# A final RMSNorm shared out over ScalarE, GpSimd and VectorE

## Chip, cores and metric

The kernel runs on one core of one Trainium2 chip. The metric is the device time of one execution in microseconds (us). Times below are those of the kernel before: the median of three runs, and one execution with the hardware profiler.

## The reference, cut to what matters

The model has two layers over 512 tokens of 1024 features. A layer is a token mixer (RWKV-7 in layer 0, a convolution module in layer 1) and a mixture of 32 gated experts, each with an RMSNorm ahead and a residual. The change touches only what stands behind the second mixture: the last RMSNorm, with weight row `final_g`.

```python
def rms_norm(x, g):
    xf = x.astype(jnp.float32)
    y = xf * lax.rsqrt(jnp.mean(xf * xf, axis=-1, keepdims=True) + RMS_EPS)
    return (y * g.astype(jnp.float32)).astype(x.dtype)
...
        h = h + hierarchical_moe(hn, ...)
    return rms_norm(h, final_g)
```

## The kernel before, in words

All is fp32. The residual stream h lies in SBUF as four tiles of 128 tokens x 1024 features (TT = 4). Each engine has its own program, written out by hand, and semaphores set the order between them; inside an engine instructions run in the order of the program. The programs are put together at the end of the kernel, in the blocks `block.sync`, `block.gpsimd`, `block.scalar`, `block.vector` and `block.tensor`.

**End of the second expert stage.** Each engine runs this stage in a loop over rounds (one round here). An expert's results go back to DRAM by indirect DMAs that GpSimd issues (L896). The last two experts' are added by TensorE instead: per tile t, `add_residual` (L1005) puts h into two banks of PSUM and `add_last` (L1012) adds the experts' rows by a product with weighted one-hot rows. Each tile's last product raises the semaphore `last_added`. VectorE then adds what comes back from DRAM (`big`, tile `back`) in `combine`: for tiles 1 to 3 first L1156 with one input in PSUM, written `h<-big,psum`, then L1156 with both in SBUF, written `h<-big,h`. Each raises `h_step`.

GpSimd's part of the loop ends with a wait for the last of `last_added` and a release of two buffers:

```python
pool.wait_ge(m.last_added.sem, TT * r + (m.last_added.before + TT))   # L919
pool.sem_inc(m.y_free, ADDED_BY_PE)
```

The profile puts this wait at L920. The loop's counter and branch stand at L878. Behind the loop GpSimd had nothing left to do.

**The final norm.** ScalarE (`act_final`) loads its table of functions and then does `act_norm_root` for each tile: wait for the tile's last `h_step`, square it and sum along the row (L518), logarithm of the mean (L522), exponential of -0.5 times that (L524), which is the reciprocal root. VectorE (`dve_final`) waits for each tile's root and does one scalar_tensor_tensor (L2681): h times the root, one number for each token, times the weight row. Its inputs h and `g_row` both lie in SBUF. SP (L2738) waits tile by tile for the product and stores it, 512 KB, to the output; then it waits for all four stores. The engines meet at L108, the end of the block.

The norms ahead of the expert stages use the same `act_norm_root` followed by `act_norm_rows` (L531), in which ScalarE multiplies h by the root in a copy.

Of the kernel before, what the change touches and what calls it, by code (L numbers as in the profile page):

```python
# [10 lines left out]
TT = T // P  # L11
# [87 lines left out]
def bass_hybrid_rwkv7_conformer_hmoe(nc, a, out):  # L99
# [4 lines left out]
    ALU = mybir.AluOpType  # L104
    ACT = mybir.ActivationFunctionType
    AX = mybir.AxisListType
    ctx = ExitStack()
    with ctx:  # L108
# [3 lines left out]
        def sem(name):  # L112
            return ctx.enter_context(nc.semaphore(name))
# [3 lines left out]
        h = h_place[:].rearrange("p (t d) -> p t d", d=D)  # L117
# [61 lines left out]
        def norm_turns(stage):  # L179

            return (Turn(norm_squares, TT * stage),
                    Turn(norm_rstd_step, sum(RSTD_STEPS[:stage])),
                    Turn(norm_hn_ready, TT * ((stage + 1) // 2)), Turn(norm_hnT_in_psum, TT * stage),
                    Turn(norm_hnT_ready, 2 * TT * stage))
# [176 lines left out]
        def sp_moe_params(m, sp):  # L361
            i = m.layer
            with nc.allow_non_contiguous_dma("small router tables"):
                sp.dma_start(m.g_col, a["norm2_g"][i].rearrange("(p c) -> p c", c=C)).then_inc(m.params_in.sem, 16)
                sp.dma_start(m.w_route[:, :, N_EXP:],
                             a["moe_w_group"][i].rearrange("(p c) g -> p c g", p=P)).then_inc(m.params_in.sem, 16)
                sp.dma_start(m.w_route[:, :, 0:N_EXP],
                             a["moe_w_expert"][i].rearrange("(p c) g -> p c g", p=P)).then_inc(m.params_in.sem, 16)
                sp.dma_start(m.b_route[:, N_EXP:],
                             a["moe_b_group"][i:i + 1, :].broadcast_to([P, N_GRP])).then_inc(m.params_in.sem, 16)  # L370
                sp.dma_start(m.b_route[:, 0:N_EXP],
                             a["moe_b_expert"][i:i + 1, :].broadcast_to([P, N_EXP])).then_inc(m.params_in.sem, 16)
# [36 lines left out]
        def sp_load_up(m, sp, e):  # L409

            n, j = m.layer * N_EXP + e, e % RING
            if e == LAST:
                sp_load_half(m, sp, e, 0, m.last_in)
                sp_load_half(m, sp, e, 1, m.up_in[j])
            elif in_halves(e):
                for half in range(2):
                    sp_load_half(m, sp, e, half, m.up_in[j])
            else:
                sp.dma_start(m.up[j], a["moe_w_gate_up"][n]).then_inc(m.up_in[j], 16)

        def sp_load_down(m, sp, e):

            n, j = m.layer * N_EXP + e, e % DOWN_RING
            sp.dma_start(m.down[j], a["moe_w_down"][n]).then_inc(m.down_in[j], 16)  # L424
# [28 lines left out]
        def sp_load_both(m, sp, e):  # L453
            sp_load_up(m, sp, e)
            sp_load_down(m, sp, e)
# [55 lines left out]
        def summed(m, rounds, t):  # L511

            return H_STEPS * rounds + 1 + max(n for n in range(H_STEPS) if SUMS[n][0] == t)

        def act_norm_root(m, act, rounds, t):

            act.wait_ge(moe[m.after].h_step, summed(moe[m.after], rounds, t))
            nc.scalar.activation(big[:, last_region:last_region + D], h[:, t, :], ACT.Square,  # L518
                                 accum_out=m.ss[:, t:t + 1]).then_inc(m.squares.sem, 1)
            rstd = m.rstd[:, t:t + 1]  # L520
            act.wait_ge(m.squares.sem, m.squares.by(t + 1))
            nc.scalar.activation(rstd, m.ss[:, t:t + 1], ACT.Ln, scale=1.0 / D, bias=rms_eps[:]).then_inc(m.rstd_step.sem, 1)  # L522
            act.wait_ge(m.rstd_step.sem, m.rstd_step.by(2 * t + 1))
            nc.scalar.activation(rstd, rstd, ACT.Exp, scale=-0.5).then_inc(m.rstd_step.sem, 1)  # L524
# [1828 lines left out]
        def sp_conv_w1(m, sp, q, b):  # L2353
            sp.dma_start(m.w1[b], a["conv_w_pw1"][q]).then_inc(m.w1_in0 if b == 0 else m.w1_in1, 16)
# [293 lines left out]
        class Final:  # L2648


            def __init__(self):
                m = Arena(big)
                self.n_params = 1
                self.hn = [m.take(D) for _ in range(TT)]
                self.g_row = m.take(D)
                self.ss, self.rstd = m.take(TT), m.take(TT)
                self.after = 1
                self.squares, self.rstd_step, self.hn_ready, _, _ = norm_turns(4)
                self.params_in, self.stored = Turn(params_in, 16 * 11), sem("final_stored")

        fin = Final()
        FINITE_STORED = 16 * TT * DEPTH
# [9 lines left out]
        def act_final(m, act, rounds):  # L2672
            nc.scalar.preload_act_table_set("natural_log_exp_and_others")
            for t in range(TT):
                act_norm_root(m, act, rounds, t)

        def dve_final(m, dve):
            dve.wait_ge(m.params_in.sem, m.params_in.by(16))
            for t in range(TT):
                dve.wait_ge(m.rstd_step.sem, m.rstd_step.by(2 * t + 2))  # L2680
                nc.vector.scalar_tensor_tensor(out=m.hn[t], in0=h[:, t, :], scalar=m.rstd[:, t:t + 1], in1=m.g_row,  # L2681
                                               op0=ALU.mult, op1=ALU.mult).then_inc(m.hn_ready.sem, 1)

        @block.sync
        def _(sp):
            sp_rwkv(rw, sp)

            sp_load_both(moe[0], sp, 2)
            sp_load_up(moe[0], sp, 5)
            sp.wait_ge(rw.pair_done, PAIRS)  # L2690
            sp_moe_params(moe[0], sp)
            sp_load_up(moe[0], sp, 6)
            sp_load_down(moe[0], sp, 3)
            sp_load_up(moe[0], sp, 0)
            for e in range(SLOTS_WHOLE, DOWN_RING):
                sp_load_down(moe[0], sp, e)
            sp_store_rows(moe[0], rw, sp, 0, 2)
            sp.wait_ge(rw.mix_freed.sem, rw.mix_freed.by(1))
            sp_load_down(moe[0], sp, 0)
            sp.wait_ge(rw.mix_freed.sem, rw.mix_freed.by(2))  # L2700
            sp_load_up(moe[0], sp, 1)
            sp_store_rows(moe[0], rw, sp, 2, TT)
            sp_load_down(moe[0], sp, 1)
            sp_load_up(moe[0], sp, 4)
            sp_load_into_h(moe[0], sp)
            rounds = sp_moe_weights(moe[0], sp)

            sp.wait_ge(moe[0].gate_up_done, FREE2 - 2 + UPS_A_ROUND * rounds)
            for b in range(2):
                sp_conv_w1(cv, sp, b, b)  # L2710
            sp_conv(cv, sp, rounds)

            sp_load_both(moe[1], sp, 0)
            sp_load_both(moe[1], sp, 1)
            sp_load_up(moe[1], sp, 6)
            sp_load_up(moe[1], sp, RING - 1)
            sp.wait_ge(cv.up_ps, 2 * C)
            sp_load_up(moe[1], sp, 5)
            sp_load_down(moe[1], sp, 4)
            sp_load_down(moe[1], sp, 5)  # L2720
            sp.wait_ge(cv.act_ready, 2 * C)
            sp_moe_params(moe[1], sp)
            sp_load_down(moe[1], sp, 6)
            sp_store_rows(moe[1], cv, sp, 0, 2)
            sp.wait_ge(cv.mix_freed.sem, cv.mix_freed.by(2))
            sp_load_both(moe[1], sp, 2)
            sp_store_rows(moe[1], cv, sp, 2, TT)
            sp_load_down(moe[1], sp, 3)
            sp_load_up(moe[1], sp, 4)
            sp_load_into_h(moe[1], sp)  # L2730
            rounds = sp_moe_weights(moe[1], sp)
            sp.wait_ge(moe[1].down_done, FREE2 + N_EXP * rounds)
            sp.dma_start(fin.g_row, a["final_g"].rearrange("(o d) -> o d", o=1).broadcast_to([P, D])
                         ).then_inc(fin.params_in.sem, 16)
            out_tiles = out.rearrange("b (t p) d -> (b t) p d", p=P)
            for t in range(TT):
                sp.wait_ge(fin.hn_ready.sem, fin.hn_ready.by(t + 1))
                sp.dma_start(out_tiles[t], fin.hn[t]).then_inc(fin.stored, 16)  # L2738
            sp.wait_ge(fin.stored, 16 * TT)

        @block.gpsimd
        def _(pool):
            pool_constants()
            pool.wait_ge(consts_ready, 2)
            pool_rwkv_masks(rw, pool)
            rounds = pool_moe(moe[0], rw, pool)
            pool_conv(cv, pool, rounds)
            pool_moe(moe[1], cv, pool)

        @block.scalar  # L2750
        def _(act):
# [80 lines left out]
```

## Time and profile before

| | |
|---|---|
| median of 3 runs | 1217.79 us (1215.91 to 1219.52) |
| the profiled execution's own time | 1218.0 us |
| its span, first to last instruction | 1216.3 us |
| TensorE busy | 1144.7 us, 94% |
| VectorE busy | 528.5 us, 43% |
| ScalarE busy | 425.1 us, 35% |
| GpSimd busy | 205.8 us, 17% |

The span is what the trace covers; the execution's own time has 1.7 us more around it. Shares of busy time are means over the whole span. For a change at the end they say little; what counts there is the timeline of the last microseconds and which wait ends last. PE is TensorE, PEld its weight load, DVE is VectorE, ACT ScalarE, POOL GpSimd and SP SyncE. A q behind an engine's name (POOLq) marks what its sequencer does.

### The profile page before, as it was taken

How to read it: one execution, taken by the hardware profiler on the slowest of the kernel's cores; microseconds unless marked ns; L12 is line 12 of the kernel's file. 1: busy time of each engine (PE TensorE's matmuls, PEld its weight loads, DVE VectorE, ACT ScalarE, POOL GpSimd, SP SyncE). 2: the span in 40 equal slices, each digit the busy share in tenths (PEclk: the TensorE clock that was granted, in tenths of full speed). 3: DMA queues.
4: the chain of work that ended last, by engine and by line, in shares of the span. 5: the costliest groups of instructions: out<-in, count | busy, mean ns of one | idle time of the engine just before them, and what ended most of it. 6: DMA issues, size and time to landing. Idle time of an engine off the chain costs nothing.

```text
span 1216.3 us, 29422 instructions
## 1 busy us (share of the span) xinstructions
PE 1144.7 (94%) x12512; PEld 626.1 (51%) x12512; DVE 528.5 (43%) x988; ACT 425.1 (35%) x823; POOL 205.8 (17%) x234
## 2 busy tenths in 40 slices
PE   6999999999999989899998889999999999998885
PEld 5365555555555644555554445544554555554442
DVE  6756564664565510511111125899941511111125
ACT  5335354454453421322121124555443321211123
POOL 3000000000000000222221110688800112221110
PEclk9999999999999989999999999999999999999898
DMA  4017311011012168799999998226702889999996
GB/s 162 3 55 294 126 50 42 21 59 42 20 59 72 74 216 330 283 358 420 423 420 422 424 376 339 70 74 255 311 0 75 324 307 425 420 422 422 422 402 255
DMA packets 53779, 281.97 MB, mean 232 GB/s; under 512 B 14956, under 2 KB 17132, under 8 KB 36496
## 3 DMA queue, kind: packets, MB, share of 16 engines
q1 hardware_dynamic: 43952, 263.73, 54.2%
q0 software_dynamic: 9408, 16.32, 3.7%
q8 instruction: 101, 1.65, 0.5%
q14 instruction: 30, 0.25, 0.1%
q10 hardware_dynamic: 288, 0.03, 0.0%
HBM read 265.84 MB, written 30.41 MB: 244 GB/s over the span
## 4 chain that ended last, share of the span: by engine, by line
PE 79%; DMA 13%; DVE 3%; ACT 2%; issue 2%; SPq 1%; DVEq 0%
PE psum L1611 15%; PE psum L976 14%; PE psum L2145 9%; PE psum L2443 8%; PE psum L1792 6%; PE psum L989 6%; DMA h<-rows 5%; DMA big<-in_moe_w_gate_up_dram 4%; DMA h<-in_moe_w_gate_up_dram 4%; PE psum L943 2%; PE psum L1916 1%; PE psum L1781 1%; PE psum L2453 1%; SPq L424 1%; PE psum L2419 1%
## 5 line engine op out<-in xcount | busy, mean ns | idle before, releaser
L976 PE MATMUL psum<-big 128*64 128x256 f32 x1536 | 190.0, 391 | 22.4 <-issue 12.7
L1611 PE MATMUL psum<-big 128*128 128x512 f32 x384 | 191.2, 618 | 1.4 <-PE psum L1916 0.3
L976 PEld LDWEIGHTS psum<-big 128*64 128x64 f32 x1536 | 107.5, 139 | 91.3 <-issue 33.8
L1110 DVE SCALAR_TENSOR_TENSOR big<-psum,big 128x128 f32<-128x128 f32 x64 | 22.5, 351 | 292.7 <-ACT big L1060 292.7
L989 PE MATMUL psum<-big 128*64 128x512 f32 x512 | 120.9, 593 | 1.2 <-DMA big<-in_moe_w_down_dram 0.8
L2145 PE MATMUL psum<-big 128*128 128x512 f32 x256 | 116.5, 608 | 0.8 <-ACT big L2546 0.8
L896 POOL DMA_INDIRECT chosen<-big x60 | 59.9, 998 | 312.3 <-ACT big L1071 142.8
L1985 ACT COPY big<-psum 128x512 f32<-128x512 f32 (+1 forms) x112 | 69.1, 649 | 107.6 <-PE psum L1792 105.2
L2388 POOL TENSOR_TENSOR big<-big 128x512 f32<-128x512 f32 x76 | 96.7, 1272 | 36.0 <-ACT big L2528 25.5
L2443 PE MATMUL psum<-big,conv_w 128*128 128x512 f32 x224 | 96.5, 592 | 0.0
L1792 PEld LDWEIGHTS psum<-big 64*64 64x64 f32 x4096 | 71.6, 134 | 48.2 <-issue 47.2
L849 POOL CAST big<-big 128x4 bf16<-128x4 f32 x4 | 0.7, 186 | 558.2 <-ACT big L601 558.1
L1611 PEld LDWEIGHTS psum<-big 128*128 128x128 f32 x384 | 64.8, 189 | 56.6 <-issue 50.4
L1792 PE MATMUL psum<-big 64*64 64x64 f32 (+1 forms) x4096 | 82.3, 227 | 5.4 <-issue 3.9
L2601 DVE SCALAR_TENSOR_TENSOR psum<-big,conv_taps,psum 128x512 f32<-128x512 f32 x123 | 82.3, 748 | 0.0
L2145 PEld LDWEIGHTS psum<-big 128*128 128x128 f32 x256 | 48.3, 194 | 58.6 <-issue 54.8
L2528 ACT ACTIVATE big<-big,conv_taps 128x512 f32<-128x512 f32 x84 | 57.2, 716 | 46.5 <-DVE big L2568 27.8
L1066 ACT COPY big<-psum 128x128 f32<-128x128 f32 x64 | 17.0, 265 | 156.4 <-PE psum L952 156.1
L2443 PEld LDWEIGHTS psum<-big,conv_w 128*128 128x128 f32 x224 | 42.6, 190 | 53.1 <-issue 53.1
L1071 ACT COPY big<-psum 128x512 f32<-128x512 f32 x64 | 37.5, 585 | 88.4 <-PE psum L989 88.4
L1095 DVE TENSOR_TENSOR big<-psum,big 128x1024 f32<-128x1024 f32 (+1 forms) x34 | 39.3, 1160 | 61.2 <-PE psum L943 61.2
L989 PEld LDWEIGHTS psum<-big 128*64 128x64 f32 x512 | 36.7, 137 | 47.3 <-issue 37.5
(290 smaller groups left out, 1392.2 us busy)
## 6 DMA issues: line engine op xcount, KB each, us to landing
big<-in_moe_w_gate_up_dram SPq DMA_DIRECT2D x40, 2048.0 KB, 31.1
big<-in_moe_w_down_dram SPq DMA_DIRECT2D x64, 1024.0 KB, 27.7
conv_w<-in_moe_w_gate_up_dram SPq DMA_DIRECT2D x8, 2048.0 KB, 31.7
h<-in_moe_w_gate_up_dram SPq DMA_DIRECT2D x8, 2048.0 KB, 26.8
big<-in_moe_w_gate_up_dram SPq DMA_DIRECT2D x16, 1024.0 KB, 12.5
big<-in_rwkv_w_rkv_dram SPq DMA_DIRECT2D x24, 512.0 KB, 4.2
chosen<-h SPq DMA_DIRECT2D x8, 1024.0 KB, 12.6
conv_w<-in_conv_w_pw_dram SPq DMA_DIRECT2D x8, 1024.0 KB, 4.7
```

Of the source, the lines that this page charges most:

```text
L896: nc.gpsimd.indirect_dma_start(chosen[m.layer], bass.IndirectOffsetOnAxis(ap=m.scatter_at[:, e:e + 1].bitcast(u32), axis=0), m.y[e % Y_RIN ...
L976: last = nc.tensor.matmul(o[half * SLOTS:(half + 1) * SLOTS, 0:F_EXP].rearrange("p (u f) -> p u f", u=2), m.xT[e // 2 % 2][:, c, (e % 2) * ...
L989: last = nc.tensor.matmul(bank[6 + e % 2][half * SLOTS:(half + 1) * SLOTS, :], m.zT[e % 2][:, k, :], m.down[j][:, k, half * 512:(half + 1) ...
L1095: return nc.vector.tensor_tensor(m.xT[p % 2][:, first:end, :], psum[:, first * P:end * P].rearrange("p (c s) -> p c s", s=P), m.g_col[:, f ...
L1611: last = nc.tensor.matmul(bank[b], m.w[:, n, c, :], x[:, c, :], start=(c == 0), stop=(c == C - 1))
L1792: last = nc.tensor.matmul(bank[b + hd][half(par ^ (hd & crossed)), at:at + w.shape[1]], lhs(hd, cp, par), w, start=True, stop=True)
L1985: nc.scalar.copy(dst, src).then_inc(done.now(), 1)
L2145: return nc.tensor.matmul(bank[4 * (t % 2) + nh], src[:, c, t * P:(t + 1) * P], wts[:, nh * 512:(nh + 1) * 512], start=(c == 0), stop=(c = ...
L2388: nc.gpsimd.tensor_tensor(out_, m.product[n % 4], m.product[(n - 1) % 4] if k == 1 else out_, ALU.add).then_inc(m.pool_tap.sem, 1)
L2443: last = nc.tensor.matmul(up_bank(q, u), m.w1[b][:, c, u, :], m.hnT[:, c, :], start=(c == 0), stop=(c == C - 1))
L2528: nc.scalar.activation(m.product[n % 4], m.u[b][:, at:at + T], ACT.Copy, scale=m.taps[:, q, at:at + 1]).then_inc(m.product_ready.sem, 1)
L2601: done[k % 2] = st.done(nc.vector.scalar_tensor_tensor(out=m.co[:, q, :] if k == DVE_TAPS[q] - 1 else acc[k % 2], in0=m.u[b][:, k:k + T], ...
```

## The change

For tiles 0 to 2 ScalarE multiplies h by the root in a copy to `hn[t]`, behind each root, and GpSimd multiplies `hn[t]` in place by the weight row. VectorE does tile 3 alone, in the old way. Two semaphores are new: `scaled` (ScalarE to GpSimd) and `last_ready` (VectorE to SP). SP stores the tiles in the same order.

```diff
                 self.params_in, self.stored = Turn(params_in, 16 * 11), sem("final_stored")
+                self.scaled, self.last_ready = sem("final_scaled"), sem("final_last_ready")
...
             for t in range(TT):
                 act_norm_root(m, act, rounds, t)
+                if t < TT - 1:
+                    act.wait_ge(m.rstd_step.sem, m.rstd_step.by(2 * t + 2))
+                    nc.scalar.activation(m.hn[t], h[:, t, :], ACT.Copy, scale=m.rstd[:, t:t + 1]).then_inc(m.scaled, 1)
 
         def dve_final(m, dve):
+            t = TT - 1
             dve.wait_ge(m.params_in.sem, m.params_in.by(16))
-            for t in range(TT):
-                dve.wait_ge(m.rstd_step.sem, m.rstd_step.by(2 * t + 2))
-                nc.vector.scalar_tensor_tensor(out=m.hn[t], in0=h[:, t, :], scalar=m.rstd[:, t:t + 1], in1=m.g_row,
-                                               op0=ALU.mult, op1=ALU.mult).then_inc(m.hn_ready.sem, 1)
+            dve.wait_ge(m.rstd_step.sem, m.rstd_step.by(2 * t + 2))
+            nc.vector.scalar_tensor_tensor(out=m.hn[t], in0=h[:, t, :], scalar=m.rstd[:, t:t + 1], in1=m.g_row,
+                                           op0=ALU.mult, op1=ALU.mult).then_inc(m.last_ready, 1)
+
+        def pool_final(m, pool):
+            pool.wait_ge(m.params_in.sem, m.params_in.by(16))
+            for t in range(TT - 1):
+                pool.wait_ge(m.scaled, t + 1)
+                nc.gpsimd.tensor_tensor(m.hn[t], m.hn[t], m.g_row, ALU.mult).then_inc(m.hn_ready.sem, 1)
...
             for t in range(TT):
-                sp.wait_ge(fin.hn_ready.sem, fin.hn_ready.by(t + 1))
+                if t < TT - 1:
+                    sp.wait_ge(fin.hn_ready.sem, fin.hn_ready.by(t + 1))
+                else:
+                    sp.wait_ge(fin.last_ready, 1)
                 sp.dma_start(out_tiles[t], fin.hn[t]).then_inc(fin.stored, 16)
...
             pool_moe(moe[1], cv, pool)
+            pool_final(fin, pool)
```

On GpSimd the end of the program, of the change: L896 issues the last result of an expert, L919 is the release behind the wait for `last_added`, L878 the end of the loop.

```order
L903 REGISTER_ALU
L919 ISA [waits y_stored0_1,y_stored1_1]
L878 REGISTER_ALU [waits rwkv_wr_in]
L878 COMPARE_AND_BRANCH
L2692 TENSOR_TENSOR big<-big 128x1024 [waits final_scaled,params_in]
L2692 TENSOR_TENSOR big<-big 128x1024 [waits final_scaled] x2
L108 UNCONDITIONAL_BRANCH
```

The three products stand behind the loop's last wait, whose semaphore is listed under its first user, `rwkv_wr_in`; before, the branch to the end followed L878 at once.

On ScalarE the last piece of the difference, tiles 0 to 2:

```order
 L517 ISA
 L518 ACTIVATE big<-h 128x1024
 L522 ACTIVATE big<-big,rms_eps 128x1
 L524 ACTIVATE big<-big 128x1
+L2679 ACTIVATE big<-h,big 128x1024
 L517 REGISTER_ALU
 L518 ACTIVATE big<-h 128x1024
 L522 ACTIVATE big<-big,rms_eps 128x1
 L524 ACTIVATE big<-big 128x1
+L2679 ACTIVATE big<-h,big 128x1024
```

Each copy stands between a tile's root and the next tile's square; behind the third comes tile 3's square.

## Rows read from the trace of the kernel before

**Rows 1.** Chain of waits, 1203 to 1217 us: start, duration, what.
```profile
1203.55 1.94 PE psum L1012 x8
...
1211.70 1.20 DVE big L2681
```

**Rows 2.** Timeline, 1199 to 1217 us: start, duration, engine, line, operation.
```profile
1199.43 1.06 ACT L518 ACTIVATE big<-h 128x1024 f32<-128x1024 f32 x1 [6.62 <-DVE h L1149]
...
1204.45 1.06 ACT L518 ACTIVATE big<-h 128x1024 f32<-128x1024 f32 x1 [0.80 <-DVE h L1156]
...
1205.52 1.28 DVE L1156 SCALAR_TENSOR_TENSOR h<-big,psum 128x1024 f32<-128x1024 f32 x1 [1.10 <-PE psum L1012]
...
1206.83 1.28 DVE L1156 SCALAR_TENSOR_TENSOR h<-big,h 128x1024 f32<-128x1024 f32 x1
1208.03 4.87 DVE L2681 SCALAR_TENSOR_TENSOR big<-h,big 128x1024 f32<-128x1024 f32 x4
1208.15 1.06 ACT L518 ACTIVATE big<-h 128x1024 f32<-128x1024 f32 x1 [1.99 <-DVE h L1156]
...
1209.34 3.92 SPq L2738 DMA_DIRECT2D out_dram<-big  x4
1209.66 0.20 ACT L524 ACTIVATE big<-big 128x1 f32<-128x1 f32 x1
```

**Rows 3.** SP's stores of L2738, by line.
```profile
L2738 SPq DMA_DIRECT2D out_dram<-big x4: 332/335/338, 1209.3 to 1212.9; - x4
...
DMA to landing us min/median/max: 2.6/2.8/2.9
```

**Rows 4.** A window of 1.3 us: busy by engine, TensorE clock, DMA share, GB/s.
```profile
1210.20:1211.50 1.30, 0.00 (x0) 0.00 (x0) 1.30 (x2) 0.00 (x0) 0.00 (x0) 0.50 0.99 406
```

**Rows 5.** Timeline of ScalarE in the second layer's norm, 739 to 748 us.
```profile
740.57 1.04 ACT L518 ACTIVATE big<-h 128x1024 f32<-128x1024 f32 x1
...
742.30 1.15 ACT L531 ACTIVATE big<-h,big 128x1024 f32<-128x1024 f32 x1
743.36 1.04 ACT L518 ACTIVATE big<-h 128x1024 f32<-128x1024 f32 x1
```

**Rows 6.** GpSimd's wait and loop end, by line: count, duration, first and last start.
```profile
L920 POOLq EVENT_SEMAPHORE  x2: 17/17/17, 743.5 to 1205.5; - x2
...
L878 POOLq COMPARE_BRANCH  x2: 39/44/49, 743.6 to 1205.7; - x2
```

**Rows 7.** Timeline around 745 us: GpSimd's first step behind the same loop.
```profile
744.82 1.28 DVE L1156 SCALAR_TENSOR_TENSOR h<-big,h 128x1024 f32<-128x1024 f32 x1
...
746.26 0.13 POOL L2375 MEMSET big<- 128x30 f32 x1 [24.32 <-DVE h L1156]
```

**Rows 8.** GpSimd products by line: min, median and max ns.
```profile
L1347 POOL TENSOR_TENSOR big<-big x1: 322/322/322, 11.4 to 11.4; 128x64 f32<-128x64 f32 x1
...
L2388 POOL TENSOR_TENSOR big<-big x76: 1264/1272/1279, 766.8 to 878.0; 128x512 f32<-128x512 f32 x76
```

**Rows 9.** VectorE beside L2388, by line.
```profile
L2601 DVE SCALAR_TENSOR_TENSOR psum<-big,conv_taps,psum x123: 743/748/753, 766.7 to 877.1; 128x512 f32<-128x512 f32 x123
```

**Rows 10.** L1339 by line, and the timeline around its first instance.
```profile
L1339 POOL TENSOR_SCALAR_AFFINE_SELECT big<-big x2: 252/794/1335, 6.1 to 10.1; 64x64 f32<-64x64 f32 x2
...
6.14 1.23 DVE L1468 SCALAR_TENSOR_TENSOR psum<-h 128x1024 f32<-128x1024 f32 x1
```

**Rows 11.** VectorE's L705 and GpSimd's L857: by line, and at 962 us.
```profile
L705 DVE TENSOR_TENSOR big<-big,token_high x4: 418/425/834, 501.8 to 962.6; 128x256 bf16<-128x256 f32 x4
...
L857 POOL TENSOR_TENSOR big<-big x6: 606/672/787, 502.3 to 963.9; 128x256 bf16<-128x256 f32 x6
...
962.42 0.78 POOL L857 TENSOR_TENSOR big<-big 128x256 bf16<-128x256 f32 x1 [6.16 <-DVE big L700]
...
962.42 1.53 POOL L857 TENSOR_TENSOR big<-big 128x256 bf16<-128x256 f32 x2 [6.16 <-DVE big L700]
...
962.30 1.18 DVE L705 TENSOR_TENSOR big<-big,token_high 128x256 bf16<-128x256 f32 x2
```

## The prediction

> **What bounds the kernel now.** I read the chain of waits first. It runs through TensorE's last products (L1005, L1012), then VectorE's last additions (L1156) and its four final multiplications of L2681, the last 1.20 us from 1211.70 [rows 1]. So the change sits at the very end of the span, where a microsecond won or lost is a microsecond of the result, and only the last 16 us of 1216.3 can move. Everything earlier is issued by the same instructions in the same order.
>
> The timeline of this end gives the dates. h of tile 2 is whole at 1204.4. TensorE's last product ends at 1205.5, VectorE adds tile 3's first term from 1205.52 and its second from 1206.83 to 1208.11. ScalarE squares tile 3 from 1208.15 and has its root at 1209.86. VectorE multiplies all four tiles without a gap from 1208.03 to 1212.90: three of them have had their root for long, since ScalarE began tile 3's square right at its h and had nothing open [rows 2]. The stores go out at 1209.34 and the last at 1212.93, each 2.6 to 2.9 us before it lands, and SP's program ends with the wait for the last landing [rows 2, 3]. 1212.93 is 1209.34 + 3.92 - 0.33. The DMA engines are full meanwhile: 403 GB/s in the 1.3 us from 1211.5, and about the same in the windows on both sides [rows 4]. A store of 0.52 MB takes 1.29 us at that, and two stores issued together land 1.29 us apart.
>
> **ScalarE: three copies added.** Before the second layer's norm the same copy (L531) stands between the same squares and roots: 1.15 us each, ended 2.88 us after the square's start, and the next square starts 2.79 us after the last [rows 5]. From tile 0's square at 1199.43 the three copies would so end at 1202.3, 1205.1 and 1207.9, and tile 3's square could start at 1207.8. Its h comes at 1208.11 before the change. So the copies cost nothing on the path. Their cover is VectorE's additions; if those came earlier, each copy would show with its 1.1 us.
>
> **VectorE: three multiplications removed.** That takes 3 x 1.20 = 3.6 us off the engine: the four last 4.87 in all, 1.28 for one and 1.20 from start to start [rows 2]. What is late next is tile 3's root: alone on its engine the last multiplication could run from 1209.90 to 1211.18, 1.7 us earlier than now. This is the gain that is offered.
>
> **GpSimd: three multiplications added, behind a wait.** They stand in its queue behind the loop of the expert stage, whose last wait (L920) is for TensorE's last sum of tile 3. The records have it pass at 1205.5 and the loop's branch end at 1205.7 [rows 6]. So the first product cannot start at 1202.4, when its copy is there; I put it at 1205.80, a tenth after the branch; the first memset of the convolution, behind the same loop, started 0.16 behind the VectorE addition that it waited for [rows 7]. The work that this wait holds up is all three products, and with them stores 0 to 2. SP's queue is in order, so tile 3's store stands behind tile 2's.
>
> Price of one product, 128x1024 f32 with both inputs in SBUF: the trace has 322 ns for 64 columns and 1272 for 512 [rows 8], 2.12 ns a column, so 2.36 us for 1024. The other bound is twice the 512 row, 2.54. I take 2.36, since the start-up is paid once. The Trainium skill ("GPSIMD Engine Reference", 3.1) gives 4497 ns for 2048 columns, so by an estimate from it 2.25 us each, and the sum below would be 0.3 us less.
>
> **Do GpSimd and VectorE run beside each other?** Where VectorE has one of its inputs in PSUM they do: the 76 additions of L2388 took 1264 to 1279 ns, and the 123 of L2601 beside them 743 to 753 [rows 8, 9]. Where VectorE reads two inputs in SBUF they do not. L1339 took 252 ns alone and 1335 beside L1468 (h twice, 1233 ns); it ended 0.1 us behind it [rows 10]. L705 takes 418 to 426 alone; its second instance took 834 and ended at 963.48, 0.28 behind the first GpSimd product, which ended at 963.20. GpSimd's second, issued at 963.16, ended at 963.95, 0.47 behind VectorE's [rows 11]. So each waits for the other, they take turns, and the waiting one has only its start-up behind it (VectorE had 0.28 left of 0.43, so 0.15 was behind it; GpSimd 0.47 of 0.61, so 0.14). The Trainium skill ("SBUF — State Buffer", "SBUF: two separate sides") says why: VectorE with two SBUF inputs and GpSimd reading SBUF share a port pair that one holds for its whole instruction. By that rule the trace agrees, and it speaks against this change: VectorE's second addition of tile 3 (h<-big,h) and its final multiplication both read twice from SBUF.
>
> **The sum**, in turns:
> - GpSimd's tile 0: 1205.80 to 1208.16. VectorE's addition from 1205.52 reads PSUM and is not touched.
> - VectorE's second addition of tile 3, issued at 1206.83, waits until 1208.16 and ends 1.28 - 0.15 = 1.13 later, at 1209.29 (now 1208.11).
> - GpSimd's tile 1: 2.36 - 0.14 = 2.22 behind that, at 1211.51.
> - Tile 3's root: 1.74 behind its h, at 1211.03. VectorE's last multiplication is issued at 1211.07, waits for GpSimd, and ends at 1211.51 + 1.13 = 1212.64 (now 1212.90).
> - GpSimd's tile 2 waits for that and ends at 1214.86.
> - Store 2 is issued at 1214.89 and lands 2.6 later, at 1217.5. Tile 3 has been ready for long, but its store goes behind and lands 1.29 later: 1218.8.
> The last landing is now at 1212.93 + 2.9 = 1215.8, so the end moves by +2.95 us. With 2.54 for a product it is +3.5. The profiled execution took 1218.0 with a span of 1216.3, and stands 0.2 above the median of the runs; on the median 1217.79 + 2.95 = 1220.7. A measurement of this kernel can tell about 0.3% from no change, 3.7 us; 2.95 is 0.24%.
>
> **Rivals.**
> - **No turns.** If both engines run these forms side by side, GpSimd's three products end at 1205.80 + 3 x 2.36 = 1212.88, store 2 lands at 1215.5 and tile 3's at 1216.8: +1.0, 1218.8. For it: L2388. Against it stand the two-input cases [rows 10, 11], and those are the forms of the end. 0.14.
> - **VectorE takes the first turn: slower.** If GpSimd starts its first product behind 1206.83, over 1.03 us later than I put it (loop exit, instructions not at hand), VectorE's addition goes first, to 1208.11. GpSimd's tile 0 ends at 1210.34, VectorE's last, issued at 1209.90, at 1211.47, GpSimd's tile 1 at 1213.69 and tile 2 at 1216.05. Store 2 lands at 1218.7 and tile 3's at 1220.0: +4.1 or more, 1221.9, 0.34%. It decides from that 1.03 us on. Against it: behind the first layer's loop GpSimd had its next instruction at hand [rows 7]. 0.08.
> - **GpSimd keeps the turn at 1211.5.** Tile 2 ends at 1213.87, VectorE's last at 1215.00, and the two stores land at 1216.5 and 1217.8: +2.0, 1219.8. Against it: at 963.20 VectorE, which waited, came ahead of the GpSimd product issued at 963.16 [rows 11]. 0.06.
> - **The gate does not hold.** If GpSimd began with its copies, at 1202.4, and both ran side by side, it would be done by 1210.3, the last multiplication ends at 1211.2 and its store lands at 1213.8: -2.0, 1215.8. The order of GpSimd's queue excludes it as far as I can see. 0.02.
>
> **How the numbers follow.** The turns as summed: 0.70, and the predicted time is theirs, 1220.7. The three runs before lie 1.9 below and 1.7 above their median, so the measured difference of two medians may well be off by 1.5. Of the 0.70 about a third comes out above +3.7 and so counts as slower: 0.23; of the 0.08 nearly all; 0.01 of the rest. Faster by over 0.3%: no case gives it, 0.02 for the scatter. Slower 0.30, same 0.68. The range goes from 1217.8 (no turns, 1218.8, less 1.0 of scatter) to 1222.9 (VectorE first, 1221.9, and 1.0).
>
> **What the profile after would show.** Right: GpSimd's first product starts within a few tenths of 1205.8; each of the three is near 2.4 us, the later two stretched by up to 1.2 of waiting; L1156's last instance takes about 2.5 us instead of 1.28 and the last multiplication about 1.6; stores 2 and 3 are issued within half a microsecond of each other near 1214.9; the chain ends in GpSimd's L2692 and not in VectorE. Wrong: a last L1156 of 1.28 us and products of 2.4 each without a gap (no turns), or a first product after 1206.8. If ScalarE's copies pushed tile 3's square behind its h, my cover for them was none. Any move ahead of 1202 us would be nothing that I foresee.

## The result, and the profile after

| | before | changed |
|---|---|---|
| median of 15 runs each | 1218.12 us (1215.41 to 1220.54) | 1221.53 us (1218.55 to 1223.29) |
| ratio, 95% interval | | 1.0029 (1.0019 to 1.0040) |
| span of the profiled execution | 1216.3 us | 1219.3 us |
| tail | 10.7 us | 13.6 us |

The kernel is 3.4 us slower by the medians, 0.29%, just inside what was set as no change; the interval goes from 2.3 to 4.9 us and excludes zero. Medians of ten to fifteen runs still scatter by a microsecond or more here. So the text below goes by the **tail** of the one profiled execution: from VectorE's start on tile 3's first term (L1156, `h<-big,psum`, the moment when TensorE's last sum is there, called the mark below) to the end of the span. It leaves out all that differs ahead of the place of the change. By the unrounded times of the traces it is 1216.26 - 1205.52 = 10.7 us in the kernel before and 1219.29 - 1205.65 = 13.6 in the changed one, +2.9 us.

The timeline of the changed kernel's end; it answers to [rows 2]:

```profile
1201.01 1.15 ACT L2679 ACTIVATE big<-h,big 128x1024 f32<-128x1024 f32 x1
...
1205.65 1.28 DVE L1156 SCALAR_TENSOR_TENSOR h<-big,psum 128x1024 f32<-128x1024 f32 x1 [1.23 <-PE psum L1012]
...
1206.57 1.15 ACT L2679 ACTIVATE big<-h,big 128x1024 f32<-128x1024 f32 x1
1206.96 2.46 DVE L1156 SCALAR_TENSOR_TENSOR h<-big,h 128x1024 f32<-128x1024 f32 x1
1208.37 7.38 SPq L2751 DMA_DIRECT2D out_dram<-big  x4
1209.46 1.06 ACT L518 ACTIVATE big<-h 128x1024 f32<-128x1024 f32 x1 [1.74 <-DVE h L1156]
...
1211.27 1.44 DVE L2685 SCALAR_TENSOR_TENSOR big<-h,big 128x1024 f32<-128x1024 f32 x1 [1.85 <-ACT big L524]
```

ScalarE's copies (L2679) stand where they were put, and its square of tile 3 starts 0.03 behind its h, as before. VectorE's second addition for tile 3 takes 2.46 us where it took 1.28, so that h is whole at 1209.42. The last product takes 1.44, and the stores now spread from 1208.37 to the last issue's end at 1215.75. GpSimd's and VectorE's lines, with min, median and max in ns, and the time from a store to its landing:

```profile
L2692 POOL TENSOR_TENSOR big<-big x3: 2347/3322/3337, 1206.0 to 1211.6; 128x1024 f32<-128x1024 f32 x3
```
```profile
L1156 DVE SCALAR_TENSOR_TENSOR h<-big,h x10: 1284/1285/2464, 733.7 to 1207.0; 128x1024 f32<-128x1024 f32 x10
L1156 DVE SCALAR_TENSOR_TENSOR h<-big,psum x6: 1271/1278/1282, 738.2 to 1205.6; 128x1024 f32<-128x1024 f32 x6
```
```profile
L2751 SPq DMA_DIRECT2D out_dram<-big x4: 332/338/431, 1208.4 to 1215.3; - x4
...
DMA to landing us min/median/max: 2.6/2.6/3.6
```

The first product took 2.35 us and the two others 3.34 and 3.32: what is over 2.35 is waiting for VectorE. All six additions with an input in PSUM kept their 1.27 to 1.28; only one of the ten that read twice from SBUF was stretched, the one that ran beside GpSimd. The last store landed 3.6 after its issue and not 2.6; it was issued 0.4 behind the store of tile 2, and landed 1.3 behind it (1218.88 against 1217.57). The chain of waits:

```profile
1203.68 1.94 PE psum L1012 x8
...
1205.79 0.04 POOLq L878
...
1205.99 2.35 POOL big L2692
1208.34 3.29 POOLq L108
1211.63 3.28 POOL big L2692
```

VectorE's L2681 is gone from it [rows 1]. Behind TensorE's last product and the loop's branch it lies on GpSimd to the end; the piece called POOLq L108 is GpSimd's second product, whose place the sequencer's last instruction takes in this view.

### The profile page after: what moved, and what is told of

Read it like the earlier page. It is cut to its first block, busy times and chain, and to the rows that moved or that the text cites. A ratio compares the mean times of both kernels' runs of the same rounds, so it can differ in the third digit from the quotient of the medians.

```text
span 1219.3 us, 29426 instructions
## 1 busy us (share of the span) xinstructions
PE 1142.8 (94%) x12512; PEld 626.8 (51%) x12512; DVE 526.5 (43%) x985; ACT 428.4 (35%) x826; POOL 214.7 (18%) x237
## 4 chain that ended last, share of the span: by engine, by line
PE 79%; DMA 13%; DVE 3%; ACT 2%; issue 2%; SPq 1%; POOL 0%; POOLq 0%; DVEq 0%
PE psum L1611 15%; PE psum L976 14%; PE psum L2145 9%; PE psum L2443 8%; PE psum L1792 6%; PE psum L989 6%; DMA h<-rows 5%; DMA big<-in_moe_w_gate_up_dram 4%; DMA h<-in_moe_w_gate_up_dram 3%; PE psum L943 2%; PE psum L1916 1%; PE psum L1781 1%; PE psum L2453 1%; PE psum L2419 1%; SPq L424 1%
## 5 line engine op out<-in xcount | busy, mean ns | idle before, releaser
L976 PE MATMUL psum<-big 128*64 128x256 f32 x1536 | 189.8, 391 | 24.1 <-issue 13.4
L896 POOL DMA_INDIRECT chosen<-big x60 | 59.9, 998 | 312.8 <-ACT big L1071 141.0
L2388 POOL TENSOR_TENSOR big<-big 128x512 f32<-128x512 f32 x76 | 96.7, 1272 | 36.0 <-ACT big L2528 25.5
```

The costliest lines, as they stand in the source:

```text
L896: nc.gpsimd.indirect_dma_start(chosen[m.layer], bass.IndirectOffsetOnAxis(ap=m.scatter_at[:, e:e + 1].bitcast(u32), axis=0), m.y[e % Y_RIN ...
L976: last = nc.tensor.matmul(o[half * SLOTS:(half + 1) * SLOTS, 0:F_EXP].rearrange("p (u f) -> p u f", u=2), m.xT[e // 2 % 2][:, c, (e % 2) * ...
L2388: nc.gpsimd.tensor_tensor(out_, m.product[n % 4], m.product[(n - 1) % 4] if k == 1 else out_, ALU.add).then_inc(m.pool_tap.sem, 1)
```

## The experiments

The kernels are built on the changed one. Tails from the profiled execution of each:

| run | edit | tail us | ratio to before (95%) |
|---|---|---|---|
| before | | 10.7 | |
| changed | | 13.6 | 1.0029 (1.0019 to 1.0040) |
| x_no_gpsimd | VectorE multiplies ScalarE's copies | 10.7 | 1.0002 (0.9988 to 1.0017) |
| x_add_in_psum | tile 3's sum stays in PSUM | 12.7 | 1.0006 (0.9993 to 1.0019) |
| x_both_in_psum | and the weight row in PSUM | 11.7 | 1.0018 (1.0001 to 1.0035) |
| x_store_order | tile 3 stored ahead of tile 2 | 12.3 | 1.0013 (1.0002 to 1.0024) |
| x_one_input | GpSimd copies only | 9.6 | one run |
| x_gate_early | GpSimd's wait moved | 13.5 | 1.0017 (1.0002 to 1.0031) |
| x_row_early | weight row loaded earlier | 13.6 | one run |
| x_gate_row_early | both | 9.9 | 1.0009 (0.9995 to 1.0022) |
| x_all_early_psum | both, all sums and row in PSUM | 10.2 | 1.0006 (0.9993 to 1.0019) |
| x_two_two | two tiles each, wait moved | 10.3 | 1.0005 (0.9992 to 1.0018) |
| x_two_two_halves | and tile 3 in halves | 11.7 | 0.9995 (0.9983 to 1.0006) |
| x_two_two_row | two tiles each, both gates moved | 8.7 | 0.9988 (0.9976 to 1.0000) |

Each tail rests on one profiled execution. The ratios bear out the large step, 1.0029 for the changed kernel against 1.0002 without GpSimd's part, but not steps of a microsecond: x_both_in_psum has a tail 1.0 us shorter than x_add_in_psum and yet the higher ratio. So what each edit gave back is shown in the trace and not in the medians.

### Who costs it: x_no_gpsimd

```diff
-            for t in range(TT - 1):
-                pool.wait_ge(m.scaled, t + 1)
-                nc.gpsimd.tensor_tensor(m.hn[t], m.hn[t], m.g_row, ALU.mult).then_inc(m.hn_ready.sem, 1)
+            for i in range(TT - 1):
+                dve.wait_ge(m.scaled, i + 1)
+                nc.vector.tensor_tensor(m.hn[i], m.hn[i], m.g_row, ALU.mult).then_inc(m.hn_ready.sem, 1)
```

> ScalarE's three copies stay, VectorE multiplies the scaled tiles 0 to 2 by the weight row and does tile 3 as before; GpSimd has no part. The tail (from VectorE's start on tile 3's first term, h<-big,psum, to the end of the span) was 10.7 us in the kernel before and 13.6 in the changed one. Theory (the copies are free, GpSimd is the cost): tile 3's square starts right at its h, VectorE's four products run without a gap, tail 10.7, time as before. Rival (the copies or the extra semaphores cost): a gap ahead of tile 3's square, tail over 11.5.

Timeline of its end:

```profile
1208.73 1.28 DVE L1156 SCALAR_TENSOR_TENSOR h<-big,psum 128x1024 f32<-128x1024 f32 x1 [0.83 <-PE psum L1012]
...
1211.25 3.49 DVE L2686 TENSOR_TENSOR big<-big 128x1024 f32<-128x1024 f32 x3
1211.37 1.06 ACT L518 ACTIVATE big<-h 128x1024 f32<-128x1024 f32 x1
...
1214.65 1.28 DVE L2688 SCALAR_TENSOR_TENSOR big<-h,big 128x1024 f32<-128x1024 f32 x1
```

VectorE's three products and its last run without a gap, tile 3's square is on time, and the tail is that of the kernel before. ScalarE's part and the two semaphores cost nothing; all of the 2.9 us is GpSimd's.

### The turns: x_add_in_psum and x_both_in_psum

```diff
-                        nc.vector.scalar_tensor_tensor(out=h[:, t, :], in0=m.back[t][:, k * D:(k + 1) * D],
+                        stays = m.layer == 1 and t >= 3
+                        nc.vector.scalar_tensor_tensor(out=banks if stays and k == 0 else h[:, t, :],
+                                                       in0=m.back[t][:, k * D:(k + 1) * D],
                                                        scalar=m.gate_now[:, k, t:t + 1],
-                                                       in1=banks if from_banks else h[:, t, :], op0=ALU.mult,
+                                                       in1=banks if from_banks or stays else h[:, t, :], op0=ALU.mult,
```

> As the changed kernel, but VectorE keeps tile 3's running sum in PSUM between its two last additions, so the second one has only one input in SBUF. Theory (turns are taken where VectorE reads two inputs in SBUF, and not else): that addition takes 1.28 us instead of 2.46 though GpSimd multiplies beside it; GpSimd's second product is not stretched (2.35), the third still is (VectorE's last product reads twice from SBUF); tail 12.7 us. Rival (VectorE is held whenever both touch SBUF, or tile 3's addition was late for another cause): the addition still takes 2.4 and the tail stays 13.6.

Its timeline, and the line of GpSimd's products:

```profile
1207.00 1.28 DVE L1157 SCALAR_TENSOR_TENSOR h<-big,psum 128x1024 f32<-128x1024 f32 x1
...
1210.12 1.64 DVE L2687 SCALAR_TENSOR_TENSOR big<-h,big 128x1024 f32<-128x1024 f32 x1 [1.84 <-ACT big L524]
```
```profile
L2694 POOL TENSOR_TENSOR big<-big x3: 2352/2356/3332, 1206.0 to 1210.6; 128x1024 f32<-128x1024 f32 x3
```

One input of one VectorE instruction moved from SBUF to PSUM: that instruction is back at 1.28 us, and of GpSimd's three products only the last is still stretched, behind VectorE's last product. Tail 12.7, as expected. The second edit takes that one away too; TensorE copies the weight row to the free banks 0 and 1:

```diff
+        def pe_final(m, pe, rounds):
...
+                last = nc.tensor.matmul(bank[half], ident[:], m.g_row[:, half * 512:(half + 1) * 512], start=True, stop=True)
...
-            nc.vector.scalar_tensor_tensor(out=m.hn[t], in0=h[:, t, :], scalar=m.rstd[:, t:t + 1], in1=m.g_row,
+            dve.wait_ge(m.g_copied, 1)
+            nc.vector.scalar_tensor_tensor(out=m.hn[t], in0=h[:, t, :], scalar=m.rstd[:, t:t + 1], in1=psum[:, 0:D],
```

> As the run before, and the weight row is also copied into PSUM by TensorE (a product with the identity) for VectorE's last product, which so has one input in SBUF too. Theory: no turns at all; GpSimd's three products 2.3 to 2.35 us each without a gap, from 1206.0 to 1213.0; VectorE's last product 1.28 us and done by 1211.4; the stores of tiles 2 and 3 go out together at 1213.0; tail 11.7 us, still 1.0 over the kernel before. Rival (the order of the stores or GpSimd's own length is all): products still 3.3 and tail 13.6.

```profile
1206.20 6.97 POOL L2702 TENSOR_TENSOR big<-big 128x1024 f32<-128x1024 f32 x3 [22.45 <-DMA big<-in_final_g_dram]
...
1210.29 1.28 DVE L2688 SCALAR_TENSOR_TENSOR big<-h,big,psum 128x1024 f32<-128x1024 f32 x1 [1.83 <-ACT big L524]
```

GpSimd's three products end in 6.97 us instead of 8.92, and VectorE's last takes 1.28. The tail is 11.7: the turns were 2.0 of the 2.9 us. The 0.9 that is left is the rival "no turns" of the prediction, as large as it said (+1.0). It lies in the stores: GpSimd's third product ends 7.3 us behind the mark, as VectorE's last did in the kernel before (7.4), but tile 3's store, issued 0.4 behind tile 2's, lands 3.6 us after its issue. The row names DMA big<-in_final_g_dram as what released GpSimd: the load of the weight row, which landed 0.1 us behind TensorE's last sum. More on that below.

### The stores: x_store_order

```diff
-            for t in range(TT):
+            for t in (0, 1, 3, 2):
```

> As the changed kernel, but SP stores tile 3 ahead of tile 2. Theory (tile 3's store waits in SP's queue behind tile 2's and then behind its data): tile 3 is stored at 1212.7 and tile 2 at 1214.94, which lands 2.63 later, the tail is 12.3 us against 13.6. Rival (the landing of the last store is not held by the one ahead of it): tail 13.2 or more.

```profile
1207.35 8.92 POOL L2692 TENSOR_TENSOR big<-big 128x1024 f32<-128x1024 f32 x3 [22.19 <-DMA big<-in_final_g_dram]
...
1212.62 1.45 DVE L2685 SCALAR_TENSOR_TENSOR big<-h,big 128x1024 f32<-128x1024 f32 x1 [1.84 <-ACT big L524]
```

The tail is 12.3: tile 3, ready 2.2 us ahead of tile 2, no longer waits for it, and the last landing comes 2.6 behind the last issue. 1.3 us of the loss are the two stores going out together; taken away alone, it overlaps with what the turns cost.

### One input on GpSimd: x_one_input

```diff
-                nc.gpsimd.tensor_tensor(m.hn[t], m.hn[t], m.g_row, ALU.mult).then_inc(m.hn_ready.sem, 1)
+                nc.gpsimd.tensor_copy(m.hn[t], h[:, t, :]).then_inc(m.hn_ready.sem, 1)
```

> As the changed kernel, but GpSimd copies h for tiles 0 to 2 instead of multiplying by the weight row; root and weight are left out for these tiles. Price of a GpSimd copy of 128x1024: not in the trace, between 0.6 (memset of 512 columns 0.53) and 2.2 us (CAST of 128 columns 0.28, in proportion). Theory (VectorE with two SBUF inputs takes turns with any GpSimd instruction that reads SBUF, one input or two, as L1339 shows): VectorE's second term of tile 3 is still stretched, by what is left of the GpSimd copy. Rival (only a GpSimd instruction with two inputs holds it): the addition takes 1.28 whatever runs beside it.

```profile
1206.13 2.01 POOL L2692 COPY big<-h 128x1024 f32<-128x1024 f32 x2 [22.53 <-DMA big<-in_final_g_dram]
...
1207.10 2.13 DVE L1156 SCALAR_TENSOR_TENSOR h<-big,h 128x1024 f32<-128x1024 f32 x1
...
1208.33 1.80 POOL L2692 COPY big<-h 128x1024 f32<-128x1024 f32 x1 [0.18 <-ACT big L2679]
```

The kernel leaves out the root and the weight row for tiles 0 to 2, so only its times within the trace are used. A GpSimd copy of 128x1024 takes 1.03 us, less than half of a product, and VectorE's addition is held by it all the same. A surprise is in the order: VectorE was issued at 1207.10, 0.07 before the first copy ended, and yet the second copy ran through first, to 1208.14; VectorE ended at 1209.23, 1.08 behind it. The trace has that second copy start at 1207.12, 0.02 behind VectorE, so the one that was issued first does not always get the turn. Where VectorE was issued 0.13 us or more before a GpSimd instruction ended (0.13 in x_two_two_halves, 0.36 and more elsewhere), it got the turn ahead of GpSimd's next in every run in which one stood behind.

### The gate: x_gate_early, x_row_early, x_gate_row_early

The gate is what holds back GpSimd's first product: in the changed kernel it started at 1205.99, 0.35 us behind the mark, though its copy was there at 1202.16.

```diff
+                if m.layer == 1:
+                    pool.wait_ge(m.last_added.sem, TT * r + m.last_added.before)
+                    pool.sem_inc(m.y_free, ADDED_BY_PE)
                 pool.wait_ge(m.slot_step, TABLE_STEPS * r + GATHER_TABLE)
...
-                pool.wait_ge(m.last_added.sem, TT * r + (m.last_added.before + TT))
-                pool.sem_inc(m.y_free, ADDED_BY_PE)
+                if m.layer == 0:
+                    pool.wait_ge(m.last_added.sem, TT * r + (m.last_added.before + TT))
+                    pool.sem_inc(m.y_free, ADDED_BY_PE)
```

(The first release of the two buffers, which stood ahead of the loop, is dropped for this layer.)

> As the changed kernel, but GpSimd's wait for TensorE's last sum stands at the head of its loop, so that its products can start when their copies are there. Theory (gate and turns): first product at 1202.3, VectorE's second term of tile 2 is held behind it (about 2.7 us instead of 1.28), the second term of tile 3 behind the second product (about 2.1), the last product on VectorE to 1212.5, tail 10.2 us, against 13.6 in the changed kernel and 10.7 before. Rival 1 (turns do not depend on the gate and GpSimd's slowness is the whole cost): tail 13 or more. Rival 2 (no turns any more once there is slack): tail 8.7.

```profile
1200.44 1.15 ACT L2684 ACTIVATE big<-h,big 128x1024 f32<-128x1024 f32 x1
...
1204.84 8.92 POOL L2697 TENSOR_TENSOR big<-big 128x1024 f32<-128x1024 f32 x3 [22.27 <-DMA big<-in_final_g_dram]
...
1205.98 2.29 DVE L1161 SCALAR_TENSOR_TENSOR h<-big,h 128x1024 f32<-128x1024 f32 x1
```
```profile
DMA to landing us min/median/max: 13.4/13.4/13.4
```

This missed: the tail is 13.5. The copy was there at 1201.6, TensorE's sum no longer stood in the way, and GpSimd began at 1204.84, when the weight row was there. SP issues that load behind five loads of the experts' rows, and it lands 13.4 us later. In the kernel before it is no better:

```profile
DMA to landing us min/median/max: 12.6/12.6/12.6
```
```profile
1192.84 0.34 SPq L2733 DMA_DIRECT2D big<-in_final_g_dram  x1
```

1192.84 + 12.6 = 1205.4, 0.1 us ahead of TensorE's last sum. Its only user there, VectorE's final product, came to its wait later than that, so no wait showed it. The next kernel issues this load from ScalarE's queue, just ahead of the table load, and SP's goes:

```diff
+            act.wait_ge(moe[1].down_done, FREE2 + N_EXP * rounds)
+            nc.scalar.dma_start(m.g_row, a["final_g"].rearrange("(o d) -> o d", o=1).broadcast_to([P, D])
+                                ).then_inc(m.params_in.sem, 16)
             nc.scalar.preload_act_table_set("natural_log_exp_and_others")
```

> As the changed kernel, but the weight row is loaded from ScalarE's queue, beside SP's loads of the experts' rows instead of behind them. In the runs so far the row landed at 1205.2 to 1205.4 in the kernels before and after, hardly ahead of TensorE's last sum (1205.5 to 1205.6); with GpSimd's wait moved to the head of its loop its first product still started only 0.18 us behind VectorE's start on tile 3's first term, when the row had landed. Theory (two gates close together, each enough by itself): the row lands before 1198, the first product still starts 0.35 behind that mark, tail 13.6. Rival (the row was the only gate): first product at 1202.3, tail 10.

```profile
1204.03 8.91 POOL L2695 TENSOR_TENSOR big<-big 128x1024 f32<-128x1024 f32 x3 [22.51 <-PE psum L1012]
```

The tail stays at 13.6: with the row alone moved, TensorE's sum holds GpSimd, which starts 0.35 us behind the mark as in the changed kernel. With both:

> Both gates moved: GpSimd's wait at the head of its loop, and the weight row from ScalarE's queue. Times against VectorE's start on tile 3's first term. Theory (two gates, then turns): first product at -3.2; VectorE's second term of tile 2 held to +0.2, the second product to 2.4, the second term of tile 3 to 3.5, the third product to 5.7, the last product on VectorE to 6.8; tail 10.0 us, between 0.5 and 0.8 under the kernel before. Rival (a third gate): first product later than -1, tail over 12.

```profile
1203.65 2.36 POOL L2700 TENSOR_TENSOR big<-big 128x1024 f32<-128x1024 f32 x1 [20.10 <-ACT big L2687]
...
1204.30 2.78 DVE L1161 SCALAR_TENSOR_TENSOR h<-big,h 128x1024 f32<-128x1024 f32 x1
...
1206.35 2.95 POOL L2700 TENSOR_TENSOR big<-big 128x1024 f32<-128x1024 f32 x1 [0.35 <-ACT big L2687]
1207.01 1.27 DVE L1161 SCALAR_TENSOR_TENSOR h<-big,psum 128x1024 f32<-128x1024 f32 x1
...
1208.31 2.07 DVE L1161 SCALAR_TENSOR_TENSOR h<-big,h 128x1024 f32<-128x1024 f32 x1
...
1210.09 2.50 POOL L2700 TENSOR_TENSOR big<-big 128x1024 f32<-128x1024 f32 x1 [0.79 <-ACT big L2687]
```

Now GpSimd starts at its copy, and the tail is 9.9, as the turns give it. But a part of that is moved and not won: the mark from which the tail counts is 1.4 us late. TensorE's last product ended at 1205.60 here and VectorE began tile 3 at 1207.01; in the kernel before it followed within 0.03. Two things fill VectorE's gap of 1.1 us ahead of tile 3 [rows 2] and run over: its addition for tile 2 is held by 1.5 us, and tile 0's sum comes about 1 us later. That second delay goes with the moved row: in all four kernels that have it VectorE begins tile 1's first term 5.1 to 5.3 us ahead of TensorE's end, in all others 5.9 to 6.5. The likely cause is that the row's load now shares DMA engines with the experts' rows; they were fully busy from 1192 to 1201 in the kernel before (share 1.00 to 1.03). From TensorE's end the tail is 11.3, more than the 10.8 before, and the ratio of 1.0009 says no better.

### Kernels that should beat both

x_two_two: GpSimd's wait moved, GpSimd takes tiles 0 and 1 and VectorE 2 and 3 as they were, ScalarE copies two tiles, and `t >= 2` in the PSUM edit.

```diff
-            for t in range(TT - 1):
+            for t in range(TT - 2):
                 pool.wait_ge(m.scaled, t + 1)
```

> A kernel that should beat both: GpSimd's wait at the head of its loop, GpSimd multiplies tiles 0 and 1, VectorE tiles 2 and 3, ScalarE copies only tiles 0 and 1, and VectorE's sums of tiles 2 and 3 stay in PSUM between their two additions. Theory: GpSimd from 1202.3 to 1207.4 with 2.35 each, no addition stretched (1.28), tile 2's product from 1208.2, tile 3's from 1209.9 to 1211.2, its store lands at 1213.9, tail 8.7 us, time 2.0 us (0.16%) under the kernel before and 5 under the changed one. Rival (turns remain): tail over 10.

```profile
1204.64 4.66 POOL L2699 TENSOR_TENSOR big<-big 128x1024 f32<-128x1024 f32 x2 [22.13 <-DMA big<-in_final_g_dram]
...
1207.20 4.38 DVE L2692 SCALAR_TENSOR_TENSOR big<-h,big 128x1024 f32<-128x1024 f32 x2
```

Missed by the late row: GpSimd was busy until 1209.30, and tile 2's product on VectorE, issued at 1207.20, waited for it. x_two_two_halves cuts tile 3's product and store in two:

```diff
+            for i in range(2):
+                sp.wait_ge(fin.last_ready, 2 + i)
+                c = slice(i * D // 2, (i + 1) * D // 2)
+                sp.dma_start(out_tiles[TT - 1][:, c], fin.hn[TT - 1][:, c]).then_inc(fin.stored, 16)
```

> As the run before, and tile 3's product and store are cut into two halves of 512 columns. Theory: the first half is ready 0.65 us earlier and its data is out of the way, the second store moves 256 KB and lands 0.6 us earlier: tail 8.1 us. Rival (a store of half the size lands no sooner, its fixed part rules): tail 8.7 or more.

```profile
1202.93 1.29 DVE L1162 SCALAR_TENSOR_TENSOR psum<-big,psum 128x1024 f32<-128x1024 f32 x1 [0.83 <-PE psum L1017]
1203.25 5.69 POOL L2701 TENSOR_TENSOR big<-big 128x1024 f32<-128x1024 f32 x2 [22.45 <-DMA big<-in_final_g_dram]
...
1205.46 1.28 DVE L2694 SCALAR_TENSOR_TENSOR big<-h,big 128x1024 f32<-128x1024 f32 x1
...
1207.32 2.83 DVE L2694 SCALAR_TENSOR_TENSOR big<-h,big 128x512 f32<-128x512 f32 x2 [0.58 <-ACT big L524]
```

Inconclusive. GpSimd started 0.36 later against VectorE than in x_two_two, VectorE's product for tile 2 came first and GpSimd's second took 3.4 us. Tile 2's store was then behind tile 1's, and the tail of 11.7 says nothing of the halves. Its median was the second lowest, 1216.41, with an interval that includes 1; whether its other executions had the turns of the profiled one is not known.

With both gates moved:

> Tiles 0 and 1 on GpSimd, 2 and 3 on VectorE, sums of tiles 2 and 3 in PSUM, both gates moved. Theory: products on GpSimd from -3.2 and -0.3, each 2.35, done at 2.1; no instruction of VectorE stretched; tile 2's product to 3.8, tile 3's from 4.4 to 5.7; tail 8.8 us, 1.9 under the kernel before (0.16%). Rival (loading the row earlier holds up the experts' rows by as much, since the DMA engines are full): VectorE's start on tile 3's first term is up to 1.3 us later against TensorE's last product, and the tail is no better than 10.

```profile
1203.34 2.37 POOL L2702 TENSOR_TENSOR big<-big 128x1024 f32<-128x1024 f32 x1 [20.18 <-ACT big L2689]
...
1205.35 1.29 DVE L1162 SCALAR_TENSOR_TENSOR psum<-big,psum 128x1024 f32<-128x1024 f32 x1
...
1206.04 2.36 POOL L2702 TENSOR_TENSOR big<-big 128x1024 f32<-128x1024 f32 x1 [0.34 <-ACT big L2689]
1206.67 1.28 DVE L1162 SCALAR_TENSOR_TENSOR h<-big,psum 128x1024 f32<-128x1024 f32 x1
...
1207.87 1.61 DVE L2695 SCALAR_TENSOR_TENSOR big<-h,big 128x1024 f32<-128x1024 f32 x1
...
1209.73 1.28 DVE L2695 SCALAR_TENSOR_TENSOR big<-h,big 128x1024 f32<-128x1024 f32 x1 [0.25 <-ACT big L524]
```

The tail is 8.7 us, 2.0 under the kernel before, and TensorE's end is no further from the mark than before (0.05). No addition is held; tile 2's product waits 0.3 for GpSimd, which costs nothing, as tile 3's root comes at 1209.7 only. The time is 1216.15 against 1217.92, ratio 0.9988 (0.9976 to 1.0000): about as much as expected, but the interval reaches 1, so that this kernel is faster at all is not shown by the times.

x_all_early_psum keeps three tiles on GpSimd (`t >= 1` in the PSUM edit):

> The changed kernel's split (three tiles on GpSimd) with everything that held it taken away: both gates moved, VectorE's sums of tiles 1 to 3 in PSUM, the weight row for its last product in PSUM. Theory: GpSimd's products from -3.2 to 4.8 with 2.35 each (the third waits for its copy, at 2.4), VectorE's last from 4.4 to 5.7, tail 8.8 us. Rival (GpSimd's length still bounds it): the third product ends behind 5.7 and the tail is over 9.5.

```profile
1206.79 1.15 ACT L2689 ACTIVATE big<-h,big 128x1024 f32<-128x1024 f32 x1
1207.84 1.04 ACT L518 ACTIVATE big<-h 128x1024 f32<-128x1024 f32 x1
1208.01 2.35 POOL L2710 TENSOR_TENSOR big<-big 128x1024 f32<-128x1024 f32 x1 [0.42 <-ACT big L2689]
...
1209.62 1.28 DVE L2696 SCALAR_TENSOR_TENSOR big<-h,big,psum 128x1024 f32<-128x1024 f32 x1 [2.50 <-ACT big L524]
```

The tail is 10.2, and by the expectation's signs the rival won. ScalarE's third copy ends at 1207.94, so tile 3's square starts at 1207.84 where its h was whole at 1207.13, and GpSimd's third product ends at 1210.36, 5.8 us behind the mark. Here the cover of the copies, which the prediction had named, is gone. GpSimd's length is a part of it only: VectorE's last product, late by the late square, ends at 1210.90, behind GpSimd's third, and its store goes out close behind tile 2's and lands 3.4 us after its issue.

## Why the prediction was right

- **Place and size.** +2.95 us was forecast, +2.9 measured in the tail, 1220.7 against a median of 1221.53. No change had been given 0.68, but 0.29% is so near to the bound of 0.3% that it was partly luck on which side the medians fell.
- **The turns** came as summed. GpSimd's first product was put at 1205.80 to 1208.16 and ran from 1205.99 to 1208.34 (0.13 of that is TensorE being later); the h of tile 3 at 1209.29, came at 1209.42; the second and third product to 1211.51 and 1214.86, were 1211.63 and 1214.91. The two PSUM edits show that it is the second SBUF input of VectorE: each gave back the microsecond that its turn had cost. What a waiting instruction has left was put at 1.13 for VectorE and measured at 1.08. The Trainium skill's rule of the shared port pair ("SBUF — State Buffer", "SBUF: two separate sides"), a GpSimd instruction that reads SBUF against VectorE with two SBUF inputs, held in every such meeting in the runs here, with GpSimd's copy of one input too (VectorE's addition went from 1.28 to 2.13 us).
- **Price of a product.** 2.36 by two rows of other sizes, 2.34 to 2.37 measured wherever it did not wait. The 2.25 estimated from the Trainium skill's "GPSIMD Engine Reference" was 0.1 low.
- **Copies free.** Shown by x_no_gpsimd, and their bound by x_all_early_psum.
- **Stores.** Landings 1.29 apart were forecast for two stores issued together; they came 1.31 apart.
- **What missed: the gate was half told.** The prediction held GpSimd back by the wait for TensorE's last sum alone. The number did not suffer. In the changed kernel the row landed at 1205.2 and TensorE's last sum was there at 1205.6; in x_both_in_psum, x_store_order and x_one_input the row came 0.1 to 0.3 us behind the sum, and GpSimd still started 0.35 us behind the mark, as it did in x_row_early without it, because the end of its loop takes that long. But the row by itself would have held GpSimd nearly as long (0.18 us behind the mark in x_gate_early), and there the tail came out 3.3 us above the expectation. That the two came so close together was luck for the sum. The row of a load with its 12.6 us to landing was there in the profile and was not read.
- **A rival that is possible**: that GpSimd keeps the turn. In the changed kernel VectorE had waited 0.36 us and got it. x_one_input shows that GpSimd can keep it, but only where VectorE had waited 0.07, so it does not bear out the rival as it was put, with a wait of 0.4.

What sets who gets the turn when both are issued within a tenth of a microsecond was not settled.

## What to carry to other kernels

Before an elementwise step is handed to GpSimd, list VectorE's instructions beside it that read twice from SBUF: each pair runs one behind the other, so a product of 2.35 us on GpSimd is 2.35 us that such a VectorE instruction cannot use. An input in PSUM avoids it, where one is at hand. And a step that is moved forward meets all that it needs anew: look up the landing of its loads as well as its waits, since a load that nobody waits for today shows in no wait.

## What the runs showed of the hardware

- GpSimd's copy of 128x1024 fp32 takes 1.03 us (x_one_input), its product of two such tiles 2.35 (changed kernel).
- A waiting instruction has some of its start-up behind it: VectorE ended 1.08 us after GpSimd let go, where it takes 1.28 alone, and GpSimd 2.2 after VectorE, of 2.35 (changed kernel and x_gate_row_early).
- Two GpSimd copies in a row kept a VectorE instruction out that was issued 0.07 us before the first ended (x_one_input).
